# Bringing the experts' results back to the tokens: one fp32 product replaced by two fp32r products on high and low parts

## What was changed

`ONET` is now the exact one-hot (the Sign of the transposed weighted one-hot), in fp32r. The router's weight of each slot (`wcap`, a sum over the 320 tokens in PSUM, by VectorE) is multiplied in by ScalarE as it copies the result out of PSUM. `YE` is then split into `YH` (ScalarE) and `YL` (VectorE), and each of the 8 products becomes two fp32r products. VectorE makes `YL` of the expert before in its place beside half (UP, 1) of chunk 0; the products wait for it.

```diff
-        hth_, htl_, oneh_, hgh_, hgl_, eath_, eatl_, _ = overlay(
+        hth_, htl_, oneh_, hgh_, hgl_, eath_, eatl_, _, onet_, _, yl_, yh_, _ = overlay(
...
-        ONEWT = take(T)
+        ONET = onet_[:, :]
+        take(T)
...
+        YL, YH = yl_[:, :], yh_[:, :]
...
             def scatter(j, bank):

-                return mm(bank[:, 0:T], YE[:, j * P:(j + 1) * P], ONEWT)
+                mm(bank[:, 0:T], YH[:, j * P:(j + 1) * P], ONET, True, False)
+                return mm(bank[:, 0:T], YL[:, j * P:(j + 1) * P], ONET, False, True)
...
                     if j == 0:
-                        pe.wait_ge(S("e_y"), e)
+                        pe.wait_ge(S("e_y_low"), e)
                         pe.wait_ge(S("e_wT"), e)
...
-            pe.wait_ge(S("e_y"), NE)
+            pe.wait_ge(S("e_y_low"), NE)
...
             def result():
-                act(YE[:, 0:512], B[6][:, :], ACT.Copy)
-                return act(YE[:, 512:], B[7][:, :], ACT.Copy)
+                act(YE[:, 0:512], B[6][:, :], ACT.Copy, scale=wcap[:, 0:1])
+                act(YE[:, 512:], B[7][:, :], ACT.Copy, scale=wcap[:, 0:1]).then_inc(S("e_y"), 1)
+
+            def result_high(v):
+
+                ac.wait_ge(S("e_y"), v)
+                act(YH, YE, ACT.Copy).then_inc(S("e_y_high"), 1)
...
                     ac.wait_ge(S("e_wT_mm"), e + 1)
-                    act(ONEWT, B[5][:, 0:T], ACT.Copy).then_inc(S("e_wT"), 1)
+                    act(ONET, B[5][:, 0:T], ACT.Sign).then_inc(S("e_wT"), 1)
...
                 if kind == DOWN and c == NCH - 1 and b:
                     ac.wait_ge(S("e_down_mm"), 2 * g + 2)
-                    result().then_inc(S("e_y"), 1)
+                    ac.wait_ge(S("e_wcap"), e + 1)
+                    result()
+                    result_high(e + 1)
...
+            def slot_weight():
+                return ve.tensor_reduce(wcap[:, 0:1], B[5][:, 0:T], AX.X, ALU.add)
+
+            def result_low(v):
+
+                ve.wait_ge(S("e_y_high"), v)
+                tt(YL, YE, YH, ALU.subtract).then_inc(S("e_y_low"), 1)
...
+                if (c, kind, b) == (5, UP, 1):
+                    ve.wait_ge(S("e_wT"), e + 1)
+                    if e:
+                        ve.wait_ge(S("e_y"), e)
+                    slot_weight().then_inc(S("e_wcap"), 1)
+                if e and (c, kind, b) == (0, UP, 1):
+                    result_low(e)
...
+            result_low(NE)
             for j in range(KD):
                 ve.wait_ge(S("e_sc_mm"), KD * (NE - 1) + j + 1)
```

More of the change, by code:

```diff
@@ L215, in build @@
         mx = sb("mx", [P, 3])
+        wcap = sb("wcap", [P, 1])
         warm = sb("warm", [P, 1])
@@ L230, in build @@
         fah_, fal_ = overlay(("ff_high", FD * T, F32R), ("ff_low", FD * T, F32R))
-        hth_, htl_, oneh_, hgh_, hgl_, eath_, eatl_, _ = overlay(
+        hth_, htl_, oneh_, hgh_, hgl_, eath_, eatl_, _, onet_, _, yl_, yh_, _ = overlay(
             ("htok_high", 3 * D, F32R), ("htok_low", 3 * D, F32R), ("onehot", 3 * P, F32R), ("hg_high", 2 * D, F32R),
-            ("hg_low", 2 * D, F32R), ("act_high", 2 * CH, F32R), ("act_low", 2 * CH, F32R), ("rest", 16, F32))
+            ("hg_low", 2 * D, F32R), ("act_high", 2 * CH, F32R), ("act_low", 2 * CH, F32R),
+            ("under_onet", 3 * P, F32), ("onet", T, F32R), ("under_y", 2 * CH, F32), ("y_low", D, F32R),
+            ("y_high", D, F32R), ("rest", 16, F32))
         _ = sb("region", [P, WORK + 2 * TD])
@@ L1084, in _ @@
                         pe.wait_ge(S("e_wT"), x + (NE + 1))
+                        pe.wait_ge(S("e_y_low"), x + (NE + 1))
                         for j in range(KD):
@@ L1371, in _ @@
                             act(EATH[:, 0, :], B[4][:, :], ACT.Copy).then_inc(S("e_turn_high"), 1)
+                        ac.wait_ge(S("e_wT_mm"), x + (NE + 1))
+                        act(ONET, B[5][:, 0:T], ACT.Sign).then_inc(S("e_wT"), 1)
                         ac.wait_ge(*again(x, PER_E - 1))
+                        ac.wait_ge(S("e_wcap"), x + (NE + 1))
                         result()
-                        ac.wait_ge(S("e_wT_mm"), x + (NE + 1))
-                        act(ONEWT, B[5][:, 0:T], ACT.Copy).then_inc(S("e_wT"), 1)
+                        result_high(x + (NE + 1))
             for j in range(KD):
@@ L1935, in _ @@
                         onehot_weights(bass.ds(e, 1)).then_inc(S("onew"), 1)
+                        ve.wait_ge(S("e_wT"), x + (NE + 1))
+                        slot_weight().then_inc(S("e_wcap"), 1)
+                        result_low(x + (NE + 1))
                         for j in range(KD):
```

## What the kernel has to compute

```
logits = (h @ w_router).astype(jnp.float32)
top_v, top_i = lax.top_k(logits, TOP_K)                  # TOP_K = 2
top_w = jax.nn.softmax(top_v, axis=-1)
combine = jnp.sum(jax.nn.one_hot(top_i, N_EXPERTS) * top_w[..., None], axis=-2)
y = jnp.zeros_like(h)
for e in range(N_EXPERTS):
    y = y + combine[..., e:e + 1] * ((silu(h @ w_gate[e]) * (h @ w_up[e])) @ w_down[e])
```

## Where the time went without the edit

| | before |
|---|---|
| time, median of 3 | 2315.53 us |
| the profiled execution: its time, its span | 2314.48 us, 2312.7 us |
| PE, DVE, ACT busy over the span | 2056.2 (89%), 1604.5 (69%), 1239.0 us (54%) |
| 1510 to 1640 us: PE, DVE, ACT busy of 130 us | 130.00, 108.08, 88.71 us |
| same stretch: granted clock of TensorE, DMA share | 1.00 (2.4 GHz), 0.91 |
| chain that ended last | issue 50%, PE 34%, DVE 10%, ACT 3%, DMA 2% |

### Profiler output for the unedited kernel

One profiled execution on the slowest core, in us unless ns is written; L12 is line 12 of the kernel. 1 busy time (PEld: TensorE's weight loads), 2 busy tenths in 40 slices (PEclk: granted clock), 3 DMA queues, 4 the chain that ended last, 5 costly groups with the idle time before them and its releaser, 6 DMA issues.

```text
span 2312.7 us, 26160 instructions
## 1 busy us (share of the span) xinstructions
PE 2056.2 (89%) x10564; PEld 1714.4 (74%) x10564; DVE 1604.5 (69%) x1904; ACT 1239.0 (54%) x1233; POOL 12.6 (1%) x27
## 2 busy tenths in 40 slices
PE   6998975877999979758678999999999999999995
PEld 4778944756999979537566787877778787877783
DVE  6987536656544376356566787888888788888885
ACT  6886522323333365222234676767666676767663
POOL 0000000000000000000000000000000000000000
PEclk9998955978999989669787999999999999999998
DMA  9992410003433523200124998999989898998990
GB/s 397 421 395 92 149 66 9 20 23 125 148 129 123 188 90 132 75 19 6 37 110 176 336 359 315 357 329 341 342 329 353 324 357 318 352 338 333 341 359 26
DMA packets 70621, 505.36 MB, mean 219 GB/s; under 512 B 8064, under 2 KB 8224, under 8 KB 11872
## 3 DMA queue, kind: packets, MB, share of 16 engines
q1 hardware_dynamic: 68112, 488.29, 56.4%
q0 software_dynamic: 2384, 15.34, 1.8%
HBM read 494.88 MB, written 8.72 MB: 218 GB/s over the span
## 4 chain that ended last, share of the span: by engine, by line
issue 50%; PE 34%; DVE 10%; ACT 3%; DMA 2%; SPq 0%; DVEq 0%; POOL 0%; ACTq 0%; POOLq 0%
PE bank L552 34%; DMA raw<-in_ada 2%; DVE wlo L389 1%; ACT L1097 1%; ACT work L1097 1%; DVE work L1487 1%; DVE work L1706 0%; PE bank L737 0%; ACT hh L1097 0%; DVE work L1579 0%; DVE work L1639 0%; DVE work L1488 0%; DMA work<-in_s_gla 0%; DVE hl L1413 0%; ACT hT L1097 0%
## 5 line engine op out<-in xcount | busy, mean ns | idle before, releaser
L389 DVE TENSOR_TENSOR wlo<-raw,whi 128x2048 fp32r<-128x2048 f32 (+1 forms) x468 | 1048.3, 2266 | 222.9 <-ACT whi L384 218.9
L384 ACT ACTIVATE whi<-raw 128x2048 fp32r<-128x2048 f32 (+1 forms) x468 | 869.1, 1893 | 100.5 <-PE bank L552 74.8
L1097 ACT ACTIVATE work<-bank 128x512 f32<-128x512 f32 (+7 forms) x316 | 146.5, 478 | 458.0 <-PE bank L552 377.5
L552 PE MATMUL bank<-whi,hg_high 128*128 128x512 f32 x896 | 369.2, 412 | 1.5 <-DVE hg_low L1856 1.5
L552 PE MATMUL bank<-whi,hg_low 128*128 128x512 f32 x896 | 355.9, 397 | 0.0
L552 PE MATMUL bank<-wlo,hg_high 128*128 128x512 f32 x896 | 355.5, 397 | 0.0
L552 PE MATMUL bank<-hh,whi 128*128 128x320 f32 x944 | 300.3, 318 | 50.0 <-DVE hl L1413 41.8
L552 PE MATMUL bank<-work 128*128 128x128 f32 (+13 forms) x1552 | 281.8, 348 | 59.2 <-DVE work L1579 12.2
L552 PE MATMUL bank<-hh,wlo 128*128 128x320 f32 x944 | 294.2, 312 | 0.0
L552 PE MATMUL bank<-hl,whi 128*128 128x320 f32 x944 | 294.1, 312 | 0.0
L552 PEld LDWEIGHTS bank<-work 128*128 128x128 f32 (+4 forms) x1552 | 206.9, 213 | 112.8 <-issue 40.8
(11 more groups left out here) (238 smaller groups left out, 1907.6 us busy)
## 6 DMA issues: line engine op xcount, KB each, us to landing
raw<-in_moe SPq DMA_DIRECT2D x336, 1024.0 KB, 4.8
raw<-in_ada SPq DMA_DIRECT2D x56, 1024.0 KB, 11.8
raw<-in_w_in SPq DMA_DIRECT2D x30, 1024.0 KB, 4.8
raw<-in_gu SPq DMA_DIRECT2D x22, 1024.0 KB, 4.8
raw<-in_down SPq DMA_DIRECT2D x16, 704.0 KB, 4.1
raw<-in_w_out SPq DMA_DIRECT2D x8, 1024.0 KB, 4.8
work<-in_s_gdn POOLq DMA_DIRECT2D x2, 2048.0 KB, 9.4
out_gdn_s<-work POOLq DMA_DIRECT2D x2, 2048.0 KB, 7.8
```

The lines of the kernel that those rows point to most:

```text
L384: ac.activation(whi[:, part(n), 0:width(n)], raw[:, n % SLOTS, 0:width(n)], ACT.Copy).then_inc(S("w_high"), 1)
L389: ve.tensor_tensor(wlo[:, n % SLOTS, 0:width(n)], raw[:, n % SLOTS, 0:width(n)], whi[:, part(n), 0:width(n)], ALU.subtract).then_inc(S("w_ ...
L552: return pe.matmul(out, lhsT, rhs, start=start, stop=stop, **k)
L1097: return ac.activation(out, in_, func, **k)
```

## On the chip

The edit cost 0.58% of the run time.

The changed kernel takes 2326.55 us (median of 6 runs, 2322.13 to 2329.96) against 2313.21 us for the kernel before beside it (6 runs, 2308.57 to 2316.24): a ratio of 1.0058, 95% interval 1.0042 to 1.0074, 13 us slower. The profiled execution after took 2326.93 us, its span is 2325.2 us (2312.7 before).

What follows compares the result with a forecast made beforehand. TensorE, never idle through the experts, was taken to set the pace, with VectorE having slack but working in program order. 2315.5 + 17.5 for seven experts + 1.4 at the end = 2334 us, expected between 2319 and 2342.

Steps and rivals of the forecast that it cites:

- Cheaper products: Products of an expert's results on TensorE: two fp32r products take 0.29 us instead of 0.54, giving back 2.0 us an expert.
- TensorE stalls 2.7 us: Low part of (GATE, 1), held up behind VectorE's wait for YL: ready at 1513.5, wanted by TensorE at 1510.84.
- Another 1.8 us before the second of the eight products: At product 1, TensorE arrives at 1519.4 and waits 1.8 us for VectorE's addition of product 0, near 1521.2.
- +2.5 us per expert: Net inside the stream: +4.5 us of stalls less 2.0 us of shorter products, seven times: +17.5 us.
- The end, +1.4 us: Last expert's products: they wait 2.3 us for the high copy and YL and are some 1 us shorter in all.
- The rival that VectorE's reserve of low parts made ahead would absorb the wait: Through the experts: TensorE doesn't stall, only shorter products and the end's 1.4 us count, 2303 us; chance of faster 0.08.

## Looking back

### Why the prediction was right in sign and mechanism, and which of its sizes were off

The main cause of the slower time is where one instruction stands in VectorE's program. The subtraction that makes the low part of an expert's result was put two weight halves ahead of the moment at which that result exists. VectorE works in program order, so it stood still for 6.07 us per expert in front of it, with a weight half ready to be split behind it. The number that shows it: with nothing but a wait for that result put into the kernel before at the same place (4.84 us of standing still), and no work added, the kernel took 2326.14 us against 2310.99 us beside it (+0.68%); the whole change costs 0.58%. And with the same subtraction two places later the changed kernel took 2298.78 us, 0.52% faster than before. The Trainium skill says in PSUM — Partial Sum Buffer, section "Engine vs sequencer instructions", that the queues of ScalarE, VectorE and GpSimd are strictly first in, first out. The trace agrees: VectorE's next split started at 1508.81 us, behind the subtraction, though ScalarE had made its high part by 1501.88.

Point by point:

- *Cheaper products, from 0.54 to 0.29 us each, eight per expert: 2.0 us.* Right. The pair takes 0.30 us in the trace, and with the cheaper products alone (no subtraction, no high copy) the kernel took 2290.09 us, 0.92% faster, the interval from expert to expert 2.65 us shorter, of which 0.67 is another effect (below). That leaves 2.0.
- *TensorE stalls 2.7 us for the low part of the next weight half.* Right: 2.67 us, in the changed kernel and in the one with the fp32 product put back, which took 2341.67 us.
- *Another 1.8 us before the second of the eight products, because VectorE's addition of the first comes late.* Nearly right: it started 1.63 us after it could have, where TensorE's clock stayed at full speed. Where the clock had dropped to 1.2 GHz behind the first stall (granted 0.50), TensorE arrived 1.36 us later and waited 0.27 us. The interval was 132.41 us in both cases.
- *+2.5 us per expert, the two stalls less the cheaper products.* Measured +2.03. With the new 128 x 1 tensor taken out of the changed kernel it is +2.69, so the reading of the waits was good to 0.2 us, and the rest is the next point.
- *Not foreseen: the new 128 x 1 tensor itself.* The prediction took every 512-column matmul to cost what it had cost. They came 0.6% closer together, 0.2326 instead of 0.2341 us. With that tensor declared and never used in the kernel before, the time from expert to expert was 0.67 us shorter and the kernel 0.41% faster (2303.96 against 2314.26 us), of which the shorter intervals are about half. The changed kernel without it was 0.77% slower than before instead of 0.58%. That it works by shifting the tensors declared behind it is the likely reason and is not shown. This term was missing from the sum.
- *The end, +1.4 us.* Mis-sized: +2.6 us. The wait for the two parts was right (2.5 us more from the start of the copy to the first product, 2.3 said), but the 1 us that shorter products were to give back didn't come. TensorE had idled 3.7 us in front of them, the granted clock from 2289 to 2295 us was 0.50 (1.2 GHz), and the second of the 320-column matmuls started 0.26 us before the third instead of 0.15. The eight products and their additions took 6.4 us, against 6.0 in the kernel before. With the cheaper products alone, where TensorE idled 1.35 us there and the granted clock stayed at 1.00, they took 4.9. With the subtraction moved, TensorE idled 3.7 us too, the clock fell only behind the third product, and they took 5.9. The Trainium skill, in TensorE: Matmul & The Clock Gate, section "What's actually happening", gives these two levels, 1.2 and 2.4 GHz. The trace agrees: 512-column matmuls stood 0.42 to 0.43 us apart at granted 0.50, which at one column a cycle is 1.2 GHz.

Together the waits and products were put at +18.9 us, and the time at 2334 us. Less 5.4 us for the tensor over eight experts and plus 1.2 at the end makes 14.7, against 13.3 measured (9.7 to 17.1 by the 95% interval). So the forecast was 5.6 us too high in its difference, and the larger error, the missing tensor, was in part offset by the smaller one at the end. The rival that VectorE's reserve of low parts made ahead would absorb the wait, 2303 us, was wrong: when VectorE stopped at 1501.60 us TensorE had work for 6.9 us more, and the next low part came only after some 9.5 us, behind the wait of 6.07, the subtraction of 1.23 and a split of about 2.25 us. Near its time the kernel comes only with the subtraction moved, 2298.78 us.

### What to carry to other kernels

When an engine with slack gets a small new task, ask first where in its program the task stands and when its input will exist. Here VectorE had some 20 us of slack in 130. The 1.2 us subtraction, together with ScalarE's high copy, cost 0.94 us per expert at the later place; at the early one it cost 3.7 us more, which is more than the 2.65 us that the bottleneck engine had gained. Place it behind the work that is already due, and look at how far ahead of the consumer that work runs. And when two versions differ by half a per cent, check how much of it one more tensor gives: here the kernel with an unused one was 0.4% faster.

### What the runs showed of the hardware that was not expected

- One more 512-byte tensor (128 x 1 float32), declared ahead of the large region and never used, brought the 512-column fp32r matmuls, each with its own weight load, from 0.2341 to 0.2328 us apart, and taking it out of the changed kernel brought them from 0.2326 back to 0.2341 or 0.2342. The granted clock reads 1.00 in these stretches, in the changed kernel outside the few microseconds behind its stalls. The cause of the shift wasn't looked for.
- After stalls of about equal length (2.7 us) the granted clock fell to 0.50 for three microseconds at one expert (1511 to 1514 us) and stayed at 1.00 at another (from 1380 us on). The drop cost nothing there, since TensorE then waited 1.36 us less for VectorE's addition and the interval was 132.41 us in both cases. At the end of the kernel, with the clock at 0.50 from 2289 to 2295 us, the last eight products took 6.4 us instead of the 4.9 at 1.00.
